# Weight remainders in two GpSimd operations per unit, and a TensorE wait for each half of K

### What is the reference?

```python
D_MODEL = 1024; SEQ = 256; CTX_LEN = 256; DEPTH = 2; D_FF = 2816

def swiglu(u, w_in, w_out):
    a, g = jnp.split(u @ w_in, 2, axis=-1)
    return (jax.nn.silu(g) * a) @ w_out

for l in range(DEPTH):
    last = l == DEPTH - 1
    # mx, mh: nine modulation vectors each, silu(c) @ mod_w[l] + mod_b[l]
    x = x + 0.5 * mx[2] * swiglu(modulate(rms_norm(x, norm_ffn1[l]), mx[0], mx[1]), ffn1_w_in[l], ffn1_w_out[l])
    h = h + 0.5 * mh[2] * swiglu(modulate(rms_norm(h, norm_ffn1[l]), mh[0], mh[1]), ffn1_w_in[l], ffn1_w_out[l])
    ux = modulate(rms_norm(x, norm_mix[l]), mx[3], mx[4])
    uh = modulate(rms_norm(h, norm_mix[l]), mh[3], mh[4])
    # token_mixer: u @ w_in, then Fourier mixing, grouped-query attention and neighbourhood
    # attention, each mapped to 1024 channels, merged by sigmoid gates, then @ w_o
    yx, yh = token_mixer(ux, uh, w_in[l], ..., not last)
    x = x + mx[5] * yx
    x = x + 0.5 * mx[8] * swiglu(modulate(rms_norm(x, norm_ffn2[l]), mx[6], mx[7]), ffn2_w_in[l], ffn2_w_out[l])
    if not last:
        h = h + mh[5] * yh
        h = h + 0.5 * mh[8] * swiglu(modulate(rms_norm(h, norm_ffn2[l]), mh[6], mh[7]), ffn2_w_in[l], ffn2_w_out[l])
return rms_norm(x, final_norm)
```

### What does the change do?

Each GpSimd remainder becomes two operations, the first over 4 of the unit's 5, 6 or 8 parts of K, the second over the rest. Each raises `w_lo_ready` by one, so all counts of that semaphore double. TensorE waits ahead of part 0 for the first half and ahead of part 4 for the second. The gate unit with the three branch weights still waits for both halves, and SyncE still waits for the whole unit.

```diff
+LO_SPLIT = 4
...
-            wait(sp, S("w_lo_ready"), g - RING + 1)
+            wait(sp, S("w_lo_ready"), (g - RING + 1) * 2)
...
             pool.wait_ge(S("w_hi_ready"), g + 1)
-            pool.tensor_tensor(w_lo[:, slot, 0:n, :], w_raw[:, slot, 0:n, :], w_hi[:, slot, 0:n, :].bitcast(F32),
-                               ALU.subtract).then_inc(S("w_lo_ready"), 1)
+            for k0, k1 in ((0, LO_SPLIT), (LO_SPLIT, n)):
+                pool.tensor_tensor(w_lo[:, slot, k0:k1, :], w_raw[:, slot, k0:k1, :], w_hi[:, slot, k0:k1, :].bitcast(F32),
+                                   ALU.subtract).then_inc(S("w_lo_ready"), 1)
...
         def products(ph, j, c, i, per, dst, hi_, lo_, k0, n, start, stop, k_wait=None):
             slot, g, _ = ph.at(j, c, i, per)
-            pe.wait_ge(S("w_lo_ready"), g + 1)
             nk = ph.kd[j]
             for kk in range(nk):
+                if kk in (0, LO_SPLIT):
+                    pe.wait_ge(S("w_lo_ready"), g * 2 + (2 if kk else 1))
...
-            slots = []
+            slots, goals = [], []
             for (j, c) in units:
                 slot, g, _ = ph.at(j, c)
-                pe.wait_ge(S("w_lo_ready"), g + 1)
                 slots.append(slot)
+                goals.append(g * 2)
...
             for kk in range(DC):
+                if kk in (0, LO_SPLIT):
+                    pe.wait_ge(S("w_lo_ready"), max(goals) + (2 if kk else 1))
...
                 slot, g, _ = ph.at(3, 0, i, 1)
-                pe.wait_ge(S("w_lo_ready"), g + 1)
+                pe.wait_ge(S("w_lo_ready"), g * 2 + 2)
```

### Where does the old version spend its time?

How to read it: one execution, slowest core, us unless ns; L and a number is a source line. 1 busy time by engine, 2 the same in 40 slices (tenths; PEclk the granted TensorE clock), 3 DMA queues, 4 the chain that set the end, 5 groups by cost and what they waited for, 6 DMA issues and landing times.

```text
span 2110.1 us, 30213 instructions
## 1 busy us (share of the span) xinstructions
PE 2022.3 (96%) x10694; PEld 1648.1 (78%) x10694; DVE 851.1 (40%) x1320; ACT 673.3 (32%) x1063; POOL 938.2 (44%) x424
## 2 busy tenths in 40 slices
PE   3899999999999999999999999999999799989998
PEld 2677777887667888878877887787788667989998
DVE  5323123347763123633123454322333665673313
ACT  3222222243453223422222242222214344444333
POOL 2244434343112444444534444444434332867886
PEclk8999999999999999999999999999999899999999
DMA  8454654244112332454354236434534421654564
GB/s 287 145 188 137 214 182 160 74 115 99 49 41 60 96 102 87 124 187 135 115 163 159 73 105 213 151 102 140 171 102 115 112 72 53 187 154 140 172 181 126
DMA packets 445425, 278.98 MB, mean 132 GB/s; under 512 B 33906, under 2 KB 407148, under 8 KB 445356
## 3 DMA queue, kind: packets, MB, share of 16 engines
q1 hardware_dynamic: 401868, 206.79, 33.4%
q10 hardware_dynamic: 43360, 71.05, 10.0%
q0 software_dynamic: 128, 0.23, 0.0%
HBM read 276.98 MB, written 1.05 MB: 132 GB/s over the span
## 4 chain that ended last, share of the span: by engine, by line
PE 81%; issue 7%; DVE 5%; POOL 4%; ACT 1%; ACTq 1%; DMA 1%; POOLq 0%; SPq 0%; DVEq 0%
PE bank L1213 25%; PE bank L1214 24%; PE bank L1215 24%; POOL w_lo L424 4%; PE bank L1283 3%; DVE rstd L1042 1%; PE bank L1469 1%; PE bank L1522 1%; ACTq L642 1%; PE bank L1540 1%; PE bank L1291 1%; DVE u_lo L884 1%; DMA tok_rows<-in_ctx 1%; DVE tmp L871 0%; PE bank L1254 0%
## 5 line engine op out<-in xcount | busy, mean ns | idle before, releaser
L424 POOL TENSOR_TENSOR w_lo<-w_raw,w_hi 128x1024 fp32r<-128x1024 f32 (+2 forms) x412 | 935.0, 2285 | 1159.2 <-ACT w_hi L456 1159.2
L1213 PE MATMUL bank<-u_hi,w_hi 128*128 128x512 f32 (+1 forms) x2016 | 742.5, 368 | 26.5 <-DVE u_lo L884 24.0
L1214 PE MATMUL bank<-u_lo,w_hi 128*128 128x512 f32 (+1 forms) x2016 | 728.1, 361 | 0.0
L1215 PE MATMUL bank<-u_hi,w_lo 128*128 128x512 f32 (+1 forms) x2016 | 727.5, 361 | 0.0
L1213 PEld LDWEIGHTS bank<-u_hi,w_hi 128*128 128x128 f32 x2016 | 386.7, 192 | 109.0 <-issue 41.5
L456 ACT ACTIVATE w_hi<-w_raw 128x1024 fp32r<-128x1024 f32 (+2 forms) x412 | 385.7, 968 | 173.6 <-PE bank L1215 167.8
L1215 PEld LDWEIGHTS bank<-u_hi,w_lo 128*128 128x128 f32 x2016 | 386.5, 192 | 57.9
L1214 PEld LDWEIGHTS bank<-u_lo,w_hi 128*128 128x128 f32 x2016 | 387.3, 192 | 55.5 <-issue 1.7
L929 DVE TENSOR_TENSOR hf<-bank,sg 128x512 f32<-128x512 f32 (+1 forms) x85 | 53.2, 626 | 583.0 <-ACT sg L551 583.0
L1213 PE MATMUL bank<-h_hi,w_hi 128*128 128x512 f32 (+1 forms) x704 | 256.6, 365 | 3.6 <-DVE x L913 3.1
L1214 PE MATMUL bank<-h_lo,w_hi 128*128 128x512 f32 (+1 forms) x704 | 255.3, 363 | 0.0
(11 more groups left out here) (152 smaller groups left out, 1587.2 us busy)
## 6 DMA issues: line engine op xcount, KB each, us to landing
w_raw<-in_ffn_w_in SPq DMA_DIRECT2D x176, 512.0 KB, 3.8
mod_w<-in_mod_w ACTq DMA_DIRECT2D x64, 1024.0 KB, 7.2
w_raw<-in_w_in SPq DMA_DIRECT2D x68, 512.0 KB, 3.6
w_raw<-in_ffn_w_out SPq DMA_DIRECT2D x64, 384.0 KB, 3.4
w_raw<-in_ffn_w_out SPq DMA_DIRECT2D x64, 320.0 KB, 3.4
mod_first<-in_mod_w SPq DMA_DIRECT2D x4, 2048.0 KB, 14.3
w_raw<-in_w_o SPq DMA_DIRECT2D x16, 512.0 KB, 4.0
w_raw<-in_w_in SPq DMA_DIRECT2D x16, 256.0 KB, 3.6
```

Source lines behind the costliest of these rows:

```text
L424: pool.tensor_tensor(w_lo[:, slot, 0:n, :], w_raw[:, slot, 0:n, :], w_hi[:, slot, 0:n, :].bitcast(F32), ALU.subtract).then_inc(S("w_lo_rea ...
L1213: pe.matmul(dst, w_hi[:, slot, kk, :], hi_[:, ka, 0:n], start=start, stop=False)
L1214: pe.matmul(dst, w_hi[:, slot, kk, :], lo_[:, ka, 0:n], start=False, stop=False)
L1215: return pe.matmul(dst, w_lo[:, slot, kk, :], hi_[:, ka, 0:n], start=False, stop=stop)
```

### What were the times without the change?

| | before |
|---|---|
| median of 3 executions (lowest to highest) | 2114.56 us (2114.05 to 2117.85) |
| span of the profiled execution, first to last instruction | 2110.1 us |
| TensorE matmul busy | 2022.3 us, 96% of the span |
| VectorE busy | 851.1 us, 40% |
| ScalarE busy | 673.3 us, 32% |
| GpSimd busy | 938.2 us, 44% |
| mean granted TensorE clock | 0.984 |
| stretch 1787 to 1863 us (gates of the second layer, 256 columns): TensorE, GpSimd busy | 76.00, 63.55 of 76 us |
| stretch 1975 to 2100 us (last feed-forward, 256 columns): TensorE, GpSimd busy | 121.44, 101.34 of 125 us |

### Faster or slower?

Run time went down by 0.59%.

The changed kernel takes 2102.11 us (median, 2099.32 to 2106.05) against 2114.31 us before (2110.66 to 2117.85): a ratio of 0.9941, with a 95% interval of 0.9928 to 0.9954, so 12.2 us less. The span of the profiled execution went from 2110.1 to 2100.7 us.

The account below looks back on a forecast made before the run. The prediction took TensorE to bound the kernel, its matmuls busy 2022.3 of 2110.1 us. Its terms: 2114.6 - 4 (early start) - 3 (start) - 2 (later boundaries) + 1 (cost) = about 2107 us, between 2100 and 2115.

Parts of the forecast that it names:

- VectorE is held until GpSimd's operation ends: At the start: VectorE's four-element column operations, 2.27 and 2.26 us, wait for GpSimd's remainder to end; about 1.15 us with halves.
- The start, 3 us: At the kernel's start: VectorE's columns done some 3 us sooner, shortening TensorE's 12.7 us wait for what follows; 3 us gained.
- Held operations at later boundaries, 2 us: At later stage boundaries: single held VectorE operations (u_lo, h_lo, gate columns) lose about 0.5 us each, 2 us together.
- The early start on half a unit, 4 us: Second layer's 256-column part: starting on first halves takes at most about 1.2 us from each of five waits; 4 us.
- The cost: Over 412 units: up to 66 us more GpSimd work, mostly in idle time; 1 us charged for the last feed-forward.
- the strongest way to slower: 256-column stages: the wait amid a unit breaks TensorE's matmul run; 40 ns in 412 units gives about 2122 us; slower 0.13.

### Why was the prediction right, and which of its steps missed?

The main cause of the gain is that VectorE is held half as long behind GpSimd's remainders, at the few places where TensorE waits for VectorE. With the remainder split and TensorE still waiting for whole units the kernel took 2105.39 us, against 2115.99 us before and 2101.23 us for the whole change on the same chip: 10.6 of 14.8 us come with the split alone. In the traces the places named below add up to about 10 us (1.9, 3.3, 2.2, 1.5 and 0.9 us); where the rest of the timed gain lies is not shown.

- **The time.** 2107 us was forecast, between 2100 and 2115, and 2102.11 us measured. Sign and range held; the gain, 12.2 us, is larger than the 7.6 us forecast.
- **VectorE is held until GpSimd's operation ends.** Right for the first split: at the start the modulation columns' operations, of four elements each, went from 2.27 to 1.19 us, and with the remainder cut in quarters to 0.65 us. It isn't the whole rule: with quarters three operations of VectorE waited 15 to 18 us, through some 22 to 26 of GpSimd's operations.
- **The start, 3 us.** The columns were to be done 3 us sooner and TensorE's wait for what follows to shrink by as much. That wait went from 12.7 to 10.8 us, 1.9 us. The columns were done 3.3 us sooner (from the reduction ahead of them to the last column operation 9.74 us before, 6.48 us after), as forecast, but then GpSimd's run was still on, and the first two operations that make u_lo, the tokens' low part, were held as well and took 2.23 us instead of 0.88 us.
- **Held operations at later boundaries, 2 us.** This is the term that was mis-sized: two places alone gave some 5.5 us. In the last feed-forward TensorE's idle time ahead of the first residual sums went from 3.41 to 0.12 us (one matmul against the same matmul of the two traces). There were four gate-column operations in a row there and not one, and with TensorE's output banks full their delay added up. Moving those four operations out of the way, with whole remainders, took TensorE's wait for x, the token sum, from 3.6 to 0.4 us. The second layer's output projection gave about 2.2 us more with the split alone. The norm ahead of the last feed-forward was 1.3 us shorter in one trace of the change, but within 0.1 us of before in another and with the split alone.
- **The early start on half a unit, 4 us.** The gain was to come from TensorE's waits for remainders, at most half a remainder from each of five. The size fits the timed difference of 4.2 us between the change and the split alone, in part by luck, as the reason given for it was in part wrong. It was read from five waits booked to GpSimd, 5.1 us. Three of them lie in the output projection, and two of these went with the split alone: GpSimd was late there because ScalarE waited for an x that a held VectorE had updated late. The longest of the five, 2.1 us, at the end of the projection, did not shrink: it was 2.7 us after. What shows in the traces as the early start's own is some 1.5 us in the output projection and 0.9 us ahead of three units at the end (gaps of 0.47, 0.39 and 0.40 us, 0.12 us each after). The rest of the 4.2 us is within the intervals.
- **The cost.** GpSimd's extra work is 72.1 us, against the at most 66 us forecast, and the 1 us charged for it shows in no stage: GpSimd had the time, busy for 48% of the span. The wait amid a unit, the strongest way to slower at a supposed 40 ns each, costs nothing measurable either. In the 256-column stages two stretches that nothing else disturbs, 76.08 us in the second layer's gates and 75.00 us in the last feed-forward, are as long after as before, and from 546 to 1635 us, over half of the kernel, the stretch between the same two matmuls is as long after as before to 0.01 us. With the remainder in quarters a price does come: 2118.59 us. Matched with the trace before, the stretches of those three long holds are 3.7, 5.7 and 11.5 us longer.

### What carries over to other kernels?

When one engine holds up another for a whole instruction, the length of that instruction sets the wait of a short one of the other engine, as long as that one gets in next: look for tiny operations that take as long as another engine's big one, then for the places where several of them stand in a row ahead of something that the bounding engine waits for. Splitting the long instruction once cost 0.175 us of an idle engine per unit and paid; splitting it in four lost everything. A wait booked to one engine can be the far end of a ring of delays that starts in another, so undo the parts of a change one by one before crediting the part that was meant to help.

### What was not expected of the hardware?

Behind an unbroken run of 30 short GpSimd operations with the remainder cut in quarters, one VectorE cast was held for 18.17 us, not for one operation of 0.69 us, and two operations with two inputs for 15.42 and 15.10 us. The Trainium skill, on the page "SBUF — State Buffer", section "Summary: rules for kernel authors", has the second engine to issue blocked until the first one finishes, when their operations contend for the shared ports; with whole and halved remainders the traces agree (2.27 and 1.19 us), but here the measurement decides: the end of the operation in front was not enough.
